# Chunked delta rule: true transposes, one residue product over both heads, X0 written across by VectorE, and a new order

### What is the reference?

```python
def rwkv7_step(state, inp):
    r_t, w_t, k_t, v_t, kk_t, ka_t = inp
    sa = jnp.einsum('bhvk,bhk->bhv', state, -kk_t)
    state = (state * w_t[:, :, None, :] + sa[..., None] * ka_t[:, :, None, :]
             + v_t[..., None] * k_t[:, :, None, :])
    return state, jnp.einsum('bhvk,bhk->bhv', state, r_t)
...
    _, y = lax.scan(rwkv7_step, state0, xs)
```

### What does the change do?

Products for the next chunk are made two pairs at a time into one bank (four products, one mask by VectorE on 128x512). Keys, values and removal vectors are turned by transpositions of both heads at once, 64 tokens by 128, and ScalarE copies each head apart. AT becomes a block matrix over both heads of a pair, with zeros in two of its quarters, and the residue of a pair is one product over 128 partitions. VectorE writes AT and X0 head by head, X0 to the other head's partitions, so that TensorE turns X0 once, and ScalarE's first copy takes half as much. TensorE's order is new: the residue of group 0 leads each level, then the turned vectors, products or part of the state step, then the residue of group 1; the rest of the state step stands between the corrections.

```diff
-        AT = z("AT", 2, PAIRS, C)
+        AT = z("AT", 2, PAIRS, 2 * C)
...
+                step(po.memset(AT[:, :, :, :], 0.0))
...
-                def product_part(c, p, k):
-
+                def pair_products(c, j, i):
+
+                    n = 3 * c + j
+                    if i == 0 and n:
+                        pe.wait_ge(S("ph_dve"), n)
                     t = slice(C * c, C * c + C)
+                    p, k = 2 * j + i // 2, i % 2
+                    for h in HEADS:
+                        x = mm(BK[h, 0, 2 * C * i:2 * C * i + 2 * C], (AA[h, p, t], RKV[h, PAIRS + p, t])[k],
+                               ALL[h, p:p + 21:20, t])
+                    if i == 3:
+                        x.then_inc(S("ph"), 1)
+
+                def products(c, j):
+                    for i in range(4):
+                        pair_products(c, j, i)
+
+                def by_token(c, p):
+
+
                     n = PAIRS * c + p
-                    if k == 0 and n >= 2:
-                        pe.wait_ge(S("ph_out"), n - 1)
-                    b = p % 2
-                    b_t, k_t, v_t = AA[:, p, t], RKV[:, PAIRS + p, t], RKV[:, 2 * PAIRS + p, t]
-                    for h in HEADS:
-                        if k < 2:
-                            x = mm(BK[h, b, 2 * C * k:2 * C * k + 2 * C], (b_t, k_t)[k][h], ALL[h, p:p + 21:20, t])
-                        else:
-                            x = mm(BK[h, b, C * (k + 2):C * (k + 3)], (b_t, k_t, v_t)[k - 2][h], IDENT[h, h])
-                    if k == 4:
-                        x.then_inc(S("ph"), 1)
-
-                def products(c, p, lo=0, hi=5):
-                    for k in range(lo, hi):
-                        product_part(c, p, k)
+                    if n:
+                        pe.wait_ge(S("ph_out"), n)
+                    t = slice(C * c, C * c + C)
+                    for k, x in enumerate((AA[:, p, t], RKV[:, PAIRS + p, t], RKV[:, 2 * PAIRS + p, t])):
+                        x = pe.transpose(BK[0:C, 1, P * k:P * k + P], x, IDENT[:, :])
+                    x.then_inc(S("bkv_t"), 1)
                 def transposed(c, g):
-                    pe.wait_ge(S(f"x0{g}"), c + 1)
+                    pe.wait_ge(S(f"x0{g}"), 2 * (c + 1))
                     if c:
-                        pe.wait_ge(S(f"x_up{g}"), (LEVELS + 1) * c)
+                        pe.wait_ge(S(f"x_up{g}"), (LEVELS + 1) * c - 1)
                     for q in range(G3):
-                        for h in HEADS:
-                            mm(BK[h, 2 + 2 * g, C * (G3 + q):C * (G3 + q) + C], XB[h, c % 2, g, 1, q, :], IDENT[h, h])
                         for h, o in CROSS:
-                            x = mm(BK[o, 3 + 2 * g, C * (G3 + q):C * (G3 + q) + C], IDENT[h, h], XB[h, c % 2, g, 1, q, :])
+                            x = mm(BK[h, 2 + 2 * g, C * (G3 + q):C * (G3 + q) + C], XB[o, c % 2, g, 1, q, :], IDENT[o, o])
                     x.then_inc(S(f"x_mm{g}"), 1)
-                def residue_pair(c, n, g, q):
-
-                    if q == 0:
-                        pe.wait_ge(S(f"x_up{g}"), (LEVELS + 1) * c + n + 1)
-                    for h, o in CROSS:
-                        x = mm(BK[o, 2 + 2 * g, C * q:C * q + C], AT[h, c % 2, G3 * g + q, :], XB[h, c % 2, g, 0, q, :])
-                    if q == G3 - 1:
-                        x.then_inc(S(f"t_mm{g}"), 1)
-
-                def corrected(c, n, g, last):
+                def residue(c, n, g):
+
+                    pe.wait_ge(S(f"x_up{g}"), (LEVELS + 1) * c + n + 1)
+                    for q in range(G3):
+                        x = mm(BK[:, 2 + 2 * g, C * q:C * q + C], AT[:, c % 2, G3 * g + q, :], XB[:, c % 2, g, 0, q, :])
+                    x.then_inc(S(f"t_mm{g}"), 1)
+
+                def corrected(c, n, g, last, beside=None):
                     pe.wait_ge(S(f"t_mask{g}"), LEVELS * c + n + 1)
                     for q in range(G3):
                         if not last:
                             for h, o in CROSS:
                                 mm(BK[h, 2 + 2 * g, cols], XB[o, c % 2, g, 1, q, :], TM[o, p, :])
+                        if beside:
+                            beside(2 * (G3 * g + q))
                         for h, o in CROSS:
                             x = mm(BK[o, 3 + 2 * g, cols], TM[o, p, :], XB[o, c % 2, g, 1, q, :])
-                    x.then_inc(S(f"x_mm{g}"), 1)
+                        if q == G3 - 1:
+                            x.then_inc(S(f"x_mm{g}"), 1)
+                        if beside:
+                            beside(2 * (G3 * g + q) + 1)
...
-                for p in range(PAIRS):
-                    products(0, p)
+                for j in range(3):
+                    products(0, j)
                 pe.wait_ge(S("wb_cp"), S5_L + 2)
                 for g in range(2):
                     transposed(0, g)
-                products(1, 0, 0, 2)
+                products(1, 0)
+                by_token(0, 0)
                 pairs = [(g, q) for g in range(2) for q in range(G3)]
                 for c in range(CHUNKS):
                     short = c == CHUNKS - 1
                     levels = SHORT_LEVELS if short else LEVELS
                     for n in range(levels):
+                        residue(c, n, 0)
+                        by_token(c, n + 1)
                         if n == 0:
-                            for q in range(G3):
-                                residue_pair(c, n, 0, q)
-                                if not short:
-                                    product_part(c + 1, 0, 2 + q)
-                            for q in range(G3):
-                                residue_pair(c, n, 1, q)
-                                if not short:
-                                    product_part(c + 1, 1, q)
-                            for g, q in pairs:
-                                if c:
+                            residue(c, n, 1)
+                            if c:
+                                for g, q in pairs:
                                     solved_pair(c - 1, LEVELS, g, q)
-                                if not short and g == 0 and q < 2:
-                                    product_part(c + 1, 1, 3 + q)
                             if short:
                                 kernel_taps()
                         elif n < 3:
                             if c:
-                                for k in range(5):
+                                for k in range(3):
                                     stepped_part(c - 1, n - 1, k)
-                            for g, q in pairs:
-                                residue_pair(c, n, g, q)
-                                if c:
-                                    stepped_part(c - 1, n - 1, 5 + G3 * g + q)
-                            if c:
-                                for k in range(11, 15):
-                                    stepped_part(c - 1, n - 1, k)
+                            if n == 2 and not short:
+                                products(c + 1, 1)
+                            residue(c, n, 1)
+                        elif n == 3:
+                            products(c + 1, 2)
+                            residue(c, n, 1)
                         else:
-                            p = 2 * n - 4
-                            products(c + 1, p, 0, 2)
                             for q in range(G3):
-                                residue_pair(c, n, 0, q)
-                                product_part(c + 1, p, 2 + q)
-                            for q in range(G3):
-                                residue_pair(c, n, 1, q)
-                                product_part(c + 1, p + 1, q)
-                            if n == 3:
-                                products(c + 1, p + 1, 3, 5)
-                            if n == 4:
-                                for q in range(G3):
-                                    removed_pair(c, 0, q)
-                                    if q < 2:
-                                        product_part(c + 1, p + 1, 3 + q)
+                                removed_pair(c, 0, q)
+                            residue(c, n, 1)
+                        state = (lambda k: stepped_part(c - 1, n - 1, 3 + k)) if c and n in (1, 2) else None
                         for g in range(2):
-                            corrected(c, n, g, n == levels - 1)
-                    for g in range(1 if not short else 0, 2):
+                            corrected(c, n, g, n == levels - 1, state)
+                            if n == LEVELS - 1:
+                                transposed(c + 1, g)
+                    if short:
+                        for p in range(levels + 1, PAIRS):
+                            by_token(c, p)
+                    for g in range(0 if short else 1, 2):
                         for q in range(G3):
                             removed_pair(c, g, q)
                     if not short:
-                        transposed(c + 1, 0)
```

(84 more changed lines are left out.)

### What does the profiler show before the change?

One profiled execution on the slowest core, in us unless ns is written; L12 is line 12 of the kernel. 1 busy time (PEld: TensorE's weight loads), 2 busy tenths in 40 slices (PEclk: granted clock), 3 DMA queues, 4 the chain that ended last, 5 costly groups with the idle time before them and its releaser, 6 DMA issues.

```text
span 1550.2 us, 39380 instructions
## 1 busy us (share of the span) xinstructions
PE 1475.7 (95%) x16474; PEld 1385.0 (89%) x16474; DVE 867.2 (56%) x1487; ACT 693.6 (45%) x1120; POOL 118.6 (8%) x257
## 2 busy tenths in 40 slices
PE   8999977778999999999999999999899999999998
PEld 7899877677799999999999999955699999999886
DVE  5678844453656676665333544366456667665222
ACT  5556243345445444443223687377535434443111
POOL 1450194030000000000000000000000000000000
PEclk9999999999999999999999999999999999999999
DMA  5223000001123323323332222320023332333331
GB/s 158 68 60 92 22 5 4 5 4 34 41 86 91 95 84 91 94 82 107 91 97 66 78 81 82 93 103 1 15 82 95 95 95 84 92 95 107 93 93 73
DMA packets 210749, 113.67 MB, mean 73 GB/s; under 512 B 8032, under 2 KB 207410, under 8 KB 210642
## 3 DMA queue, kind: packets, MB, share of 16 engines
q1 hardware_dynamic: 210034, 109.93, 24.5%
q10 hardware_dynamic: 608, 2.16, 0.4%
HBM read 109.95 MB, written 2.13 MB: 72 GB/s over the span
## 4 chain that ended last, share of the span: by engine, by line
PE 89%; ACT 4%; issue 3%; DVE 3%; SPq 1%; DMA 0%; DVEq 0%; ACTq 0%
PE BK L668 86%; PE BK L1246 2%; ACT XB L1304 1%; ACT PTT L1304 1%; SPq L398 0%; ACT L1304 0%; DVE WLO L1817 0%; DVE SS L1817 0%; ACT ALL L1304 0%; ACT WHI L1304 0%; PE BK L1180 0%; ACT PR L1304 0%; DMA PRAW<-in_ffn_conv_b_dram 0%; DVE MQA L1817 0%; DVE TM L1817 0%
## 5 line engine op out<-in xcount | busy, mean ns | idle before, releaser
L1817 DVE TENSOR_TENSOR WLO<-RAW,WHI 128x1024 fp32r<-128x1024 f32 (+1 forms) x182 | 236.2, 1298 | 135.8 <-ACT WHI L1304 134.8
L1304 ACT ACTIVATE WHI<-RAW 128x1024 fp32r<-128x1024 f32 (+1 forms) x182 | 202.6, 1113 | 224.4 <-PE BK L668 223.5
L668 PE MATMUL BK<-YNH,WHI 128*128 128x264 f32 (+1 forms) x1216 | 248.2, 285 | 0.0
L668 PE MATMUL BK<-YNL,WHI 128*128 128x264 f32 (+1 forms) x1216 | 247.4, 285 | 0.0
L668 PE MATMUL BK<-YNH,WLO 128*128 128x264 f32 (+1 forms) x1216 | 247.4, 285 | 0.0
L668 PE MATMUL BK<-XNH,WHI 128*128 128x258 f32 (+1 forms) x1056 | 216.3, 286 | 0.6 <-DVE XNL L1824 0.6
L668 PE MATMUL BK<-XNH,WLO 128*128 128x258 f32 (+1 forms) x1056 | 213.5, 284 | 0.0
L668 PE MATMUL BK<-XNL,WHI 128*128 128x258 f32 (+1 forms) x1056 | 213.0, 283 | 0.0
L668 PEld LDWEIGHTS BK<-YNH,WHI 128*128 128x128 f32 x1216 | 189.2, 188 | 0.3 <-issue 0.2
L668 PEld LDWEIGHTS BK<-YNL,WHI 128*128 128x128 f32 x1216 | 188.6, 188 | 0.0
L668 PEld LDWEIGHTS BK<-YNH,WLO 128*128 128x128 f32 x1216 | 188.2, 189 | 0.0
(11 more groups left out here) (299 smaller groups left out, 2252.8 us busy)
## 6 DMA issues: line engine op xcount, KB each, us to landing
RAW<-in_ffn_w_up_dram SPq DMA_DIRECT2D x88, 512.0 KB, 3.9
RAW<-in_ffn_w_down_dram SPq DMA_DIRECT2D x32, 704.0 KB, 4.7
RAW<-in_odd_w_in_dram SPq DMA_DIRECT2D x24, 512.0 KB, 3.9
RAW<-in_even_w_in_dram SPq DMA_DIRECT2D x22, 512.0 KB, 3.9
CB<-cum_dram SPq DMA_DIRECT2D x8, 528.0 KB, 8.3
RAW<-in_even_w_out_dram SPq DMA_DIRECT2D x8, 512.0 KB, 4.2
RAW<-in_odd_w_out_dram SPq DMA_DIRECT2D x8, 512.0 KB, 4.1
XIN<-in_x_dram ACTq DMA_DIRECT2D x4, 512.0 KB, 5.7
```

The source lines that it names most:

```text
L668: return pe.matmul(o, l, r, start=start, stop=stop, skip_group_check=check)
L1304: return nc.scalar.activation(o, i, f, **kw)
L1817: return nc.vector.tensor_tensor(o, x, y, op)
```

### How fast was the old version?

| | us |
|---|---|
| time, median of 3 (lowest to highest) | 1548.06 (1547.34 to 1549.85) |
| the profiled execution, its own time | 1551.88 |
| its span | 1550.2 |
| TensorE busy in the span | 1475.7 (95%) |
| VectorE busy | 867.2 (56%) |
| ScalarE busy | 693.6 (45%) |

### What was expected?

It took no engine as full: a 20 us chunk was bound by a chain of waits, mostly TensorE's. Gains of 1, 0.7, 0.8 and 0.8 less 1.2 net 2.1 us, times eight and a half: 18 us, so 1530 (1512 to 1550).

### Did it help?

Run time went up by 4.0%.

| | before | after |
|---|---|---|
| time, median | 1548.95 us | 1610.23 us |
| lowest to highest, 4 runs each | 1547.34 to 1551.12 | 1607.17 to 1614.45 |
| span of the profiled execution | 1550.2 us | 1605.5 us |
| TensorE busy in the span | 1475.7 us | 1551.7 us |
| TensorE's records in the span | 16474 | 15256 |

The ratio is 1.0397, with a 95% interval of 1.0363 to 1.0430. In the profiled executions all of it lies in the chunk stage: from its first product to the first product of the normalisation behind it the stage took 186.19 to 369.08 us before and 186.14 to 424.59 us after, 55.6 us more, and the spans differ by 55.3 us.

What follows compares the result with a forecast made beforehand.

Steps and rivals of the forecast that it cites:

- The residue over the whole array takes no less array time: Chunk stage, TensorE: the whole-array residue saves no array time, as it can't share the array with other quarters; no cost counted.
- The strongest rival: Chunk stage: un-interleaved residue adds 22 us, half-height operations and copies 10, against gains of about 20: about 1560 us; slower 0.16.
- Fewer records were taken for less time: TensorE, each chunk: nearly 700 records cut by about 140; residue 120 to 60, identity copies 72 to 18, turned X0 48 to 24.
- 1 us a chunk had been counted as a gain: TensorE, each chunk: 1 us gained from the identity products, 23.6 and about 17 us of busy time, partly overlapped.
- a fifth fewer "issue" gaps: TensorE's idle time, 23.9 us of it "issue" in 29 gaps: a fifth fewer gains 0.7 us a chunk.
- the waits for the BKV copies: TensorE's 6.3 us of waits for ScalarE's BKV copies: their going gains 0.8 us a chunk.
- The new order: TensorE, each chunk: group 0's residue going first, with X0 turned inside the last level, gains 0.8 us.
- 1.2 us in every chunk: Charge for VectorE's half-height AT and X0 operations and ScalarE's six more copies, mostly in idle time.

### Why was the prediction wrong?

The forecast was 1530 us, a gain of 18 us; the kernel lost 61 us. The main cause is one part of the change: the residue as a product over the whole array. Put alone into the kernel before, with the block matrix AT and the half-height operations that write it, it made 1607.2 us out of 1551.2; with the same operands in the same order, but as quarter products, 1559.4 us. The shape, with the place of its products within a group, is thus worth 47.7 us in the old order, and taking back the shape alone in the changed kernel gave 31.8 us.

- **"The residue over the whole array takes no less array time", with nothing charged for it.** This is the step that failed: the sum that gives 18 us has no term for the residue's shape. Measured in the changed kernel, three whole-array products (six records, 64 columns) take 0.72 us, and 0.8 us with the change of shape; six quarter products (twelve records) issued back to back take about 0.35 us (22 records of the NG products start in 0.64 us). And the quarter products had cost almost nothing, as copies, state steps and corrections ran beside them in the other quarters. Ten groups a chunk at 0.8 us are 8 us of TensorE to itself. With the whole-array residue put alone into the kernel before, TensorE was busy for 23.2 us a chunk, with the same operands in quarters for 15.3; the idle time of about 4.5 us a chunk took up some 3.6 us of the 8, and 4.3 us a chunk went onto the path (24.1 against 19.8 us).
- **The strongest rival had it, but too small and too unlikely.** It let the residue lose "half of its 1.06 us a level", 22 us in all, for a time of 1560 us. The kernel before held a better price: 24 records of whole-array f32 idle products with 128 columns take 2.84 us near the start of the span, 0.11 to 0.12 us apart, four times the 0.03 us of a quarter record. The prediction used neither spacing.

```profile
12.10 2.84 PE L668 MATMUL BK<-IDENT 128*128 128x128 f32 x24
```

- **Fewer records were taken for less time.** The count came out exactly (697 to 558 a chunk, 139 fewer), and TensorE's busy time rose from 15.1 to 23.5 us a chunk. A record in a quarter of the array comes every 0.03 us, a whole one every 0.11 to 0.12 us. The three true transpositions of a pair replaced twelve records but hold TensorE for 0.42 us by themselves, and each pair has a ScalarE copy more; taking them back as well gave 11.5 us, where 1 us a chunk had been counted as a gain.
- **The waits did go, and were no gain.** The prediction counted on a fifth fewer "issue" gaps; all of them went, 19.8 us over six chunks, and the waits for the BKV copies fell from 5.4 to 1.1 us. But TensorE was now 94% busy: the engine had turned from one that waited into the limit of the stage. With residue and turned vectors back in quarters the gaps stayed away (1.7 us), and TensorE waited 12.5 us for VectorE's masks instead, against 2.3 us in the kernel before.
- **The new order gained nothing.** With residue and turned vectors back in quarters the kernel took 1566.9 us, 15.7 us over the kernel before. What makes up the 15.7 us wasn't separated: the half-height operations, which cost 9.6 us in the old order, the order itself, X0 written across, the merged products, and the clock, which stood at half for 20.5 us of the stage against 3.4 us (at most 8.5 us, by an estimate from the two).
- **Half-height operations: the size was right by luck, the place wrong.** The prediction charged 1.2 us in every chunk for them and the extra copies, 10 us. In the old order they cost nothing measurable in a chunk without GpSimd's work (19.8 us against 19.9); their 9.6 us lie in the main at the start of the stage and in a stretch at half clock. Beside GpSimd's long operations one takes 1.25 us instead of 0.37, and in the second chunk of the changed kernel TensorE waited 4.6 us behind them. With GpSimd's work on the S5 rotation left out the changed kernel took 1600.8 us, 9.4 us less.
- **The clock wasn't in the sum.** Ahead of the first chunk TensorE stood idle for up to 3.0 us, waiting for X0, and then ran at a granted clock of 0.50, the 1.2 GHz level, from 196 to 208 us. With idle products in those waits it stayed at 1.00, the first chunk ended 5.2 us earlier, and the kernel took 1600.5 us, 9.7 us less. This and the 9.4 us don't add: in both runs the second chunk fell from 30.6 to under 25 us, in this one with GpSimd still at work.

Of the 61.3 us, then: 31.8 for the shape of the residue in the new order, 11.5 for the transpositions and their copies, and 18 that weren't divided further, among them the half-height operations beside GpSimd's work, the clock and the order. The shares aren't strictly additive: the residue's product cost 47.7 us in the old order, where its neighbours had run beside it. Some 36 us of that is the 4.3 us a chunk (an estimate, for eight and a half chunks); part of the rest is the clock, at half for 27.3 us of the stage with the whole-array residue and for 13.7 us with the quarters.

Why a whole-array record of 64 columns still takes 0.11 to 0.12 us wasn't tried. The page "TensorE: Matmul & The Clock Gate" of the Trainium skill, Part 3, "The mechanism", says that a weight load overlaps a running product only where their row groups differ. That fits: whole-array products share their row groups, quarter products alternate between two, and the trace has 0.11 to 0.12 against 0.03 us a record; no run here tests it. "TensorEngine Tiling (Array Packing)" of the Trainium skill, "Key Properties", says that a change of tiling mode drains the engine; the trace agrees between quarter and whole-array products, with about 0.09 us at such a change, and shows none between the residue and the transpositions.

### What carries over to other kernels?

A product over the whole array that replaced two in its quarters saved instructions here, not time. Price such a product by the start-to-start distance of whole-array records in the same trace, and add what used to run in the other quarters meanwhile. Where quarter products of different kinds interleave, TensorE's busy time is a union: products that are "partly overlapped" can already be nearly free, and a change that ends the overlap pays for both sides. A wait that goes is a gain only if the next one is shorter: here waits for masks took the place of the "issue" gaps. Splitting a VectorE operation by partitions doubled its cost (0.74 us a pair for 0.36), and beside GpSimd's long operations a pair took 2.5 us, so look at what GpSimd does at that moment before doing it.

### What was not expected of the hardware?

- F32 records over the whole array came 0.11 to 0.12 us apart with 64 columns (six in 0.72 us) and with 128 (24 idle records in 2.84 us): half the columns saved nothing. 64x64 records with 64 columns came at 0.03 us each, four in 0.12 us; with 128 columns it was 0.06 us (16 in 1.02 us), so there half the columns did save half.
- VectorE's operation with two operands in SBUF took 0.35 to 0.37 us for 64x192 as for 128x192, and 1.25 us beside GpSimd's 128x528 operations. Beside GpSimd's short operations (128x16 to 128x64) a pair still took 0.73 to 0.82 us.
- The clock fell to half in the middle of the stage too, without a long wait ahead of it. In the changed kernel with idle products in the waits ahead of the first chunk it was 0.57 from 338 to 346 us, TensorE busy throughout; the longest wait in the 10 us before was 1.16 us. Executions of one kernel differ in it: two of the changed kernel took 1607.2 us at mean granted clocks of 0.989 and 0.991, the other two 1613.2 and 1614.5 us at 0.985 and 0.987. The 10 us before the stretch, and the stretch:

```profile
328.00:338.00 10.00, 8.58 (x212) 7.63 (x211) 6.75 (x19) 3.37 (x9) 0.00 (x0) 1.00 0.01 2
338.00:346.00 8.00, 8.00 (x127) 7.19 (x127) 2.13 (x7) 2.52 (x8) 0.00 (x0) 0.57 0.01 2
```
